# Norm sums of six chunks and six of ten rotations moved to VectorE, and the first modulation rows asked for at once

### What does this kernel compute?

```python
def rmsnorm(x, g, eps=NORM_EPS):
    y = xf * lax.rsqrt(jnp.mean(xf * xf, axis=-1, keepdims=True) + eps)
    return (y * g.astype(jnp.float32)).astype(x.dtype)

def apply_rope(x, cos, sin):
    half = x.shape[-1] // 2
    x1, x2 = xf[..., :half], xf[..., half:]
    out = jnp.concatenate([x1 * cos - x2 * sin, x2 * cos + x1 * sin], axis=-1)
    ...
def first_block(x, c, w_mod, ...):
    sc = jax.nn.silu(c)
    for layer in range(DEPTH):                        # DEPTH = 2
        mod = sc @ w_mod[layer] + b_mod[layer]
        shift1, scale1, gate1, shift2, scale2, gate2 = [m[:, None, :] for m in jnp.split(mod, 6, axis=-1)]
        h = rmsnorm(x, g_attn[layer]) * (1.0 + scale1) + shift1
        o = mixer_layer(h, w_in[layer], w_out[layer], ...)   # ropes of 32 and of 64 rows, three attentions
        x = x + gate1 * o
        h = rmsnorm(x, g_mlp[layer]) * (1.0 + scale2) + shift2
        ...
        x = x + gate2 * ((jax.nn.silu(g) * u) @ w_down[layer])
    return rmsnorm(x, g_final)

def second_block(x, mem, ...):
    h = rms_norm(x, ln1_w[l]);  proj = h @ w_in[l]
    ...                                               # recurrence xr, xg; banded attention q, k, v
    x = x + mixed @ w_out[l]
    h = rms_norm(x, ln2_w[l])
    x = x + memory_cross_attention(h, mem_n, ...)
    h = rms_norm(x, ln3_w[l])
    x = x + hierarchical_moe(h, ...)
    return rms_norm(x, final_norm_w)
```

### What was edited?

In four norms VectorE adds the squares of chunks 0 to 5 into the buffer of the reciprocal, and TensorE sums that buffer and chunks 6 and 7. The six rotations per layer with heads of 64 rows are made by VectorE in four multiplications of 32 rows that write to the other half of the head; the table of sines carries the sign. The eight first chunks of modulation rows have a semaphore each and are requested without waits. The copy of the layer's columns stands ahead of the norm's reciprocal.

```diff
+SUMMED = KD - 2
+TURNED = 4
 def load_first(k):
-    if k >= 5:
-        sp.wait_ge(s["mod_used"], k - 4)
-    sp.dma_start(first_w[:, k, :, :], mod_rows(0, 0, k)).then_inc(s[f"mod_in{k % 5}"], 16)
+    sp.dma_start(first_w[:, k, :, :], mod_rows(0, 0, k)).then_inc(s[f"mod_in{k}"], 16)
...
+            def norm_summed(n):
+
+                pe.wait_ge(s["sq_used"], n * KD + SUMMED)
+                mm(bank[7][:, :], onesD, rs[:, :], start=True, stop=False)
+                for k in range(SUMMED, KD):
+                    norm_chunk(n, k)
...
-                    if h - 1 in ROPE:
+                    if h - 1 in ROPE[:TURNED]:
...
                     proj_half(bank[d % 2], i, j, normed_lo).then_inc(s["tiles_done"], 1)
-                    norm_chunk(2 * l + 1, d - 2)
...
-                norm(2 * l + 1, KD - 2)
+                norm_summed(2 * l + 1)
...
-                if 3 <= h < KD + 3:
-                    norm_chunk(2 * L + 1, h - 3)
+                if h == KD + 3:
+                    norm_summed(2 * L + 1)
...
-            to_x(IN2, 64, 7, normed_lo, arrived)
+            to_x(IN2, 64, normed_lo, arrived)
+            norm_summed(7)
...
+            def sum_square(n, k):
+
+                dve.wait_ge(s["sq_ready"], n * KD + (k + 1))
+                if k == 1:
+                    vec.tensor_tensor(rs[:, :], sq[:, 0, :], sq[:, 1, :], ALU.add).then_inc(s["sq_used"], 2)
+                elif k > 1:
+                    dve.wait_ge(s["sq_used"], n * KD + k)
+                    vec.tensor_tensor(rs[:, :], rs[:, :], sq[:, k % 2, :], ALU.add).then_inc(s["sq_used"], 1)
...
                 with dve.If(l > 0):
                     proj_rest(l, 0)
+                    dve.wait_ge(s["x_updated"], l * 24 + KD)
+                    vec.tensor_copy(pc[:, :].rearrange("p (o c) -> p o c", o=1), pcall[:, bass.ds(l, 1), :])
                     dve.wait_ge(s["std_ready"], 2 * l + 1)
                     vec.reciprocal(rs[:, :], std[:, :]).then_inc(s["rs_ready"], 1)
                 dve.wait_ge(s["rs_ready"], l + 1)
-                link(vec.tensor_copy(pc[:, :].rearrange("p (o c) -> p o c", o=1), pcall[:, bass.ds(l, 1), :]))
...
-                        dve.wait_ge(s["rot_done"], l * len(ROPE) + (r + 1))
-                        link(vec.tensor_tensor(rot[:, r % 2, :], bank[2 + r % 2][:, :], kc[:, si:si + T], ALU.mult))
+                        if r < TURNED:
+                            dve.wait_ge(s["rot_done"], l * TURNED + (r + 1))
+                            link(vec.tensor_tensor(rot[:, r % 2, :], bank[2 + r % 2][:, :], kc[:, si:si + T], ALU.mult))
+                        else:
+                            n = HD // 2
+                            for p in range(0, P, n):
+                                to = p + n if p % HD == 0 else p - n
+                                ins = vec.tensor_tensor(rot[to:to + n, r % 2, :], raw[p:p + n, r % 2, :], kc[p:p + n, si:si + T], ALU.mult)
+                            link(ins)
...
                     add_to_x(d, bank[d % 2], GT1)
+                    if 1 <= d <= SUMMED:
+                        sum_square(2 * l + 1, d - 1)
...
+            sum_square(2 * L + 1, 0)
+            sum_square(2 * L + 1, 1)
             rec_gated(0)
+            sum_square(2 * L + 1, 2)
             proj_rest2(4)
             rec_gated(1)
+            sum_square(2 * L + 1, 3)
             rec_gated(2)
+            sum_square(2 * L + 1, 4)
             proj_rest2(5)
             rec_gated(3)
+            sum_square(2 * L + 1, 5)
...
             def beside_out2(d):
+
+                if 1 <= d <= SUMMED:
+                    sum_square(7, d - 1)
```

More of the change, by code:

```diff
@@ L148 @@
 CH_ATT = sum(3 if job[0] == "A" else 1 for job in JOBS)
-CH_LAYER = 4 + CH_NORM + CH_ROPE * len(ROPE) + N_LOGSIG + CH_ATT + 2 + CH_MLP * FT
+CH_LAYER = 3 + CH_NORM + CH_ROPE * len(ROPE) + N_LOGSIG + CH_ATT + 2 + CH_MLP * FT
 def build(nc, a):
@@ L271, in build @@
         fw = kc[:, 0:D]
-        names = """consts_in tables_in mod_copied x_in rows_in lam_in w6_in fb_in mod_in0 mod_in1 mod_in2 mod_in3 mod_in4
+        names = """consts_in tables_in mod_copied x_in rows_in lam_in w6_in fb_in mod_in0 mod_in1 mod_in2 mod_in3 mod_in4 mod_in5 mod_in6 mod_in7
             mod_rest0 mod_rest1
             w_in0 w_in1 w_in2 w_in3 w_in4 rows_turned cols_copied silu_c lam_exp lam2_abs lam2_exp mod_used
-            next_added mod_next0 mod_next1 mod_next2 mod_next3 mod_turned x_turned x_updated setup_ready rs_ready fin_gain fin_root sq_ready sq_used std_ready hn_ready h_ready
+            next_added mod_turned x_turned x_updated setup_ready rs_ready fin_gain fin_root sq_ready sq_used std_ready hn_ready h_ready
             tiles_done down_done acc_copied rot_done rope_done fz_done z_ready z_abs z_exp decay_ready chain s_done
@@ L406, in load_next @@
                     sp.wait_ge(s["mod_used"], l * MOD_CHUNKS + (MOD_FIRST + MOD_REST + n - 3))
-                sp.dma_start(next_w[:, n % 4, :, :], mod_rows(next_layer(l), 0, n)).then_inc(s[f"mod_next{n % 4}"], 16)
+                sp.dma_start(next_w[:, n % 4, :, :], mod_rows(next_layer(l), 0, n)).then_inc(s[f"mod_in{n % 4}"], 16)
             def slot_free(l, i):
@@ L629, in mod_next @@
             def mod_next(l, n):
-                pe.wait_ge(s[f"mod_next{n % 4}"], 16 * (n // 4 + 1))
+                pe.wait_ge(s[f"mod_in{n % 4}"], 16 * (n // 4 + 2))
                 mod_products(bank[4], next_w[:, n % 4, :, :], n)
@@ L789, in _ @@
             for k in range(KD):
-                pe.wait_ge(s[f"mod_in{k % 5}"], 16 * (k // 5 + 1))
+                pe.wait_ge(s[f"mod_in{k}"], 16)
                 mod_products(bank[0], first_w[:, k, :, :], k)
@@ L822, in _ @@
                             pe.wait_ge(s["rope_done"], l * len(ROPE) + (r - 1))
-                        R = K_RA if h - 1 < 4 else K_RB
-                        mm(bank[2 + r % 2][:, :], kc[:, R:R + P], raw[:, r % 2, :], start=True, stop=True).then_inc(s["rot_done"], 1)
+                        mm(bank[2 + r % 2][:, :], kc[:, K_RA:K_RA + P], raw[:, r % 2, :], start=True, stop=True).then_inc(s["rot_done"], 1)
                     if h == FZ_AT:
@@ L971, in route_chunk, with to_x @@
                 ins.then_inc(s["x_tok_turned"], 1)
-            def to_x(i0, first, n, lo, arrived, chunk=None):
-                if chunk is None:
-                    chunk = lambda k: norm_chunk(n, k)
+            def to_x(i0, first, lo, arrived, chunk=None):
                 for d in range(KD):
@@ L984, in to_x @@
                         proj_half(bank[d % 2], i, j, lo).then_inc(s["tiles_done"], 1)
-                        if d == 2:
-                            chunk(0)
-                        chunk(d - 1)
+                        if chunk is not None:
+                            if d == 2:
+                                chunk(0)
+                            chunk(d - 1)
                     elif d == 0:
                         proj_pair(i, lo, arrived)
-                chunk(KD - 1)
+                if chunk is not None:
+                    chunk(KD - 1)
             def arrived(k):
@@ L1055, in arrived @@
                 pe.wait_ge(s["o_low"], DEPTH * (PAIRS - 2) + (k + 1))
-            to_x(i, 72, 8, lambda k: o_lo[k], arrived, route_chunk)
+            to_x(i, 72, lambda k: o_lo[k], arrived, route_chunk)
             pe.wait_ge(s["logits_out"], 2)
@@ L1709, in _ @@
             vec.tensor_scalar(pc2[:, NPRM2 + CT:NPRM2 + 2 * CT], small[:, 48:52], -8.0, None, ALU.mult)
+            link(vec.tensor_copy(pc[:, :], pcall[:, 0, :]))
             dve.wait_ge(s["std_ready"], 1)
             vec.reciprocal(rs[:, :], std[:, :]).then_inc(s["rs_ready"], 1)
+            def sum_square(n, k):
[5 more added lines that the diff above has]
+                    vec.tensor_tensor(rs[:, :], rs[:, :], sq[:, k % 2, :], ALU.add).then_inc(s["sq_used"], 1)
             def norm_recip(n):
@@ L1836, in _ @@
             dve.wait_ge(s["mod_turned"], 1)
-            link(vec.tensor_tensor(pcall[:, 0, SH1:GT1], pcall[:, 0, SH1:GT1], bank[6][:, 0:2 * KD], ALU.add))
+            link(vec.tensor_tensor(pc[:, SH1:GT1], pc[:, SH1:GT1], bank[6][:, 0:2 * KD], ALU.add))
             CH0 = base[1]
@@ L2290, in constants @@
         k[:, at_c:at_c + T] = np.cos(ang.astype(np.float64))
+        low = p % dim < dim // 2
         k[:, at_s:at_s + T] = np.sin(ang.astype(np.float64))
-        for m in range(P):
-            low = m % dim < dim // 2
-            k[m + dim // 2 if low else m - dim // 2, at_r + m] = -1.0 if low else 1.0
+        if dim == HD:
+            k[:, at_s:at_s + T] *= np.where(low, 1.0, -1.0)[:, None]
+        else:
+            for m in range(P):
+                k[m + dim // 2 if low[m] else m - dim // 2, at_r + m] = -1.0 if low[m] else 1.0
     dist = p[:, None] - np.arange(T)[None, :] + (T - P)
```

### Where does the old version spend its time?

The page is one execution under the profiler, slowest core; times in us unless marked ns, Lnnn a source line. Parts: engine busy times, 40 slices in busy tenths (PEclk is TensorE's granted clock), DMA queues, the critical chain, the costliest instruction groups (busy, mean ns, idle before and its releaser), DMA issues.

```text
span 2510.9 us, 31819 instructions
## 1 busy us (share of the span) xinstructions
PE 2302.8 (92%) x11384; PEld 1579.6 (63%) x11384; DVE 1170.8 (47%) x2263; ACT 855.0 (34%) x1564; POOL 80.7 (3%) x84
## 2 busy tenths in 40 slices
PE   6999999999998999889999999989988799889886
PEld 3766567888886775668888867857865333333332
DVE  5345746534535347745435444864443422323335
ACT  3224733322323225633323244463333121212122
POOL 0000000000000000000000000000000111111110
PEclk8997899999999997999999999999999799999998
DMA  7761044323333640033233322203415599999996
GB/s 264 221 197 53 2 152 134 101 76 105 97 89 101 206 151 18 2 104 98 93 101 101 100 68 80 95 12 101 134 34 215 225 389 388 418 402 398 415 398 263
DMA packets 214549, 414.32 MB, mean 165 GB/s; under 512 B 20951, under 2 KB 177249, under 8 KB 197857
## 3 DMA queue, kind: packets, MB, share of 16 engines
q1 hardware_dynamic: 200833, 398.68, 44.7%
q0 software_dynamic: 11520, 8.43, 1.1%
q10 hardware_dynamic: 2016, 4.81, 0.5%
HBM read 420.24 MB, written 25.17 MB: 177 GB/s over the span
## 4 chain that ended last, share of the span: by engine, by line
PE 78%; DMA 8%; DVE 7%; issue 4%; ACT 3%; SPq 0%; ACTq 0%; DVEq 0%; PEldq 0%; POOLq 0%; PEld 0%
PE bank L729 10%; PE bank L731 9%; PE bank L730 9%; PE bank L657 7%; PE bank L659 6%; PE bank L658 6%; DMA arena<-in_expert_up_w 6%; PE bank L1101 5%; PE bank L1102 3%; PE bank L1110 3%; PE bank L776 2%; PE bank L750 2%; PE bank L637 2%; PE bank L613 2%; PE bank L766 2%
## 5 line engine op out<-in xcount | busy, mean ns | idle before, releaser
L657 PE MATMUL bank<-hT_r,arena_r 128*128 128x512 f32 x704 | 297.7, 423 | 21.3 <-DVE arena_r L1647 11.1
L1101 PE MATMUL bank<-arena,xT 128*64 128x512 f32 x560 | 265.9, 632 | 48.8 <-DMA arena<-in_expert_up_w 34.6
L659 PE MATMUL bank<-hT_r,arena_r 128*128 128x512 f32 x704 | 278.1, 395 | 0.0
L731 PE MATMUL bank<-hT_r,arena_r 128*128 128x512 f32 x704 | 275.5, 391 | 0.0
L1102 PE MATMUL bank<-arena,xT 128*64 128x512 f32 x560 | 266.3, 633 | 0.0
L658 PE MATMUL bank<-arena_r 128*128 128x512 f32 x656 | 259.3, 395 | 0.0
L730 PE MATMUL bank<-arena_r,S_r 128*128 128x512 f32 x528 | 207.3, 393 | 0.0
L2205 DVE TENSOR_TENSOR hT<-hT,bank 64x512 f32<-64x512 f32 x80 | 54.8, 685 | 321.8 <-PE bank L1089 295.5
L1101 PEld LDWEIGHTS bank<-arena,xT 128*64 128x64 f32 x560 | 79.2, 145 | 166.2 <-issue 150.9
L657 PEld LDWEIGHTS bank<-hT_r,arena_r 128*128 128x128 f32 x704 | 134.8, 192 | 76.1 <-issue 19.4
L659 PEld LDWEIGHTS bank<-hT_r,arena_r 128*128 128x128 f32 x704 | 134.3, 191 | 29.7
(11 more groups left out here) (428 smaller groups left out, 4385.5 us busy)
## 6 DMA issues: line engine op xcount, KB each, us to landing
arena<-in_expert_gate_w SPq DMA_DIRECT2D x32, 2048.0 KB
arena<-in_expert_up_w SPq DMA_DIRECT2D x32, 2048.0 KB
arena<-in_expert_down_w SPq DMA_DIRECT2D x32, 2048.0 KB, 14.1
arena<-in_w_up SPq DMA_DIRECT2D x88, 512.0 KB, 5.0
arena<-in_w_in SPq DMA_DIRECT2D x68, 512.0 KB, 6.1
arena<-in_w_mod SPq DMA_DIRECT2D x32, 1024.0 KB, 6.7
arena<-in_w_down SPq DMA_DIRECT2D x40, 512.0 KB, 4.0
S<-in_w_mod SPq DMA_DIRECT2D x16, 1024.0 KB, 5.0
```

What stands on the lines that cost most here:

```text
L657: mm(b[:, :], w_h, hT_r[:, k, :], start=start, stop=False)
L659: return mm(b[:, :], w_l, hT_r[:, k, :], start=False, stop=stop)
L731: return mm(b[:, :], w_slot(arena_r, i, piece)[:, at:at + P], hi, start=False, stop=stop)
L1101: mm(bank[half][gate0:gate0 + SUB, :], x, expert_weights(slot, 0)[:, k, :], start=k == 0, stop=k == KD - 1)
```

### How long did it take before?

| | |
|---|---|
| median of 3 runs | 2513.39 us (2510.89 to 2514.07) |
| the profiled execution | 2512.78 us, its span 2510.9 us |
| TensorE busy | 2302.8 us (92%) |
| VectorE busy | 1170.8 us (47%) |
| ScalarE busy | 855.0 us (34%) |
| chain that ended last, by engine | PE 78%, DMA 8%, DVE 7%, issue 4%, ACT 3% |

### What happened to the run time?

The edit saved 1.5% of the run time.

The changed kernel takes 2475.22 us (median of 4 runs, 2474.32 to 2476.35) against 2513.64 us before (2510.89 to 2514.07): 38.4 us less, ratio 0.985 with a 95% interval of 0.9833 to 0.9867. The forecast was 2484 us with a range of 2475 to 2495: the direction is right, the gain was put at 29.7 us. The profiled executions lie 36.4 us apart (spans 2510.9 and 2474.5 us).

What follows compares the result with a forecast made beforehand. The prediction took TensorE to bound the kernel where the change acts; 10.3 (rotations) + 17.2 (norms) - 1.0 + 2.7 (start) + 0.5 (copy) = 29.7 us saved, giving 2484 us, range 2475 to 2495.

Steps and rivals of the forecast that it cites:

- Rotations, forecast 10.3 us: Input projection, two layers: 12 rotations of 0.86 us each leave TensorE, 10.3 us saved.
- a multiplication of 32 rows takes as long as one of 128: Rotated projection tiles: each 32-row multiplication takes 0.69 us, so VectorE needs about 4.1 us, well inside TensorE's 6.67 us.
- The rival of the forecast: Both layers: 32-row operations several times slower than 0.69 us, ScalarE holds back accumulator copies; about 2525 us; slower given 0.02.
- Start, forecast 3.2 us with the copy: Kernel start: asking at once fills 2.7 us of the DMA hole at 25 to 30 us; copying columns gives 0.5 us.
- The wait for the rows stayed on the chain: Kernel start: the 12.27 us wait for the last modulation rows doesn't vanish, since the bytes stay.
- Norms, forecast 17.2 us less 1.0 us: Four norms go from eight chunks to three: 20 products of 0.86 us saved, 17.2 us, less 1.0 us.
- a tail half a microsecond longer in the second out-projection: Norm of the second out-projection: last three products stand behind the last tile, so its tail grows by half a microsecond.
- The 0.5 us for ScalarE's wait in the second block: Third changed norm: ScalarE must wait for VectorE's convolution before squaring chunk 2, costing 0.5 us.

### Why was the forecast right in kind and too small?

**The main cause.** The change made the kernel 38.4 us faster (2513.64 to 2475.22) mainly because TensorE no longer makes 12 rotations and 20 norm products, unrounded float32 products of 0.86 to 0.905 us each, on a path that TensorE bounds. With such products given back to the changed kernel at the 33 places that the change had emptied (12 and 21, see the norms below), unread and unwaited for, it took 2508.5 us instead of 2475.2. In its trace it stood at the experts' router where the kernel with the changed start alone stood: 4.7 us ahead of the kernel before, that one 4.9, the changed kernel 37.0. No run shows that the additions and 32-row multiplications cost VectorE's side any time. The products' own price is 29.3 us; the start and what the clock may have given are told below.

**Rotations, forecast 10.3 us: right.** A projection tile with a rotation took 7.53 us before and 6.67 us after; the rotations alone on VectorE made the kernel 10.1 us faster. The forecast assumed that a multiplication of 32 rows takes as long as one of 128. It does: four took 2.77 us, 0.69 us each, so a rotated tile cost VectorE 4.2 us of the 6.67 that it has. The rival of the forecast, 32-row operations several times slower that hold back the accumulator copies, fell with that number. The Trainium skill, Vector Engine (DVE) Microarchitecture Reference, section 3.8, says that an operation on 32 partitions can write to any of the four quarters of 32 at no cost. The trace agrees as far as it goes, with 0.69 us for 32 rows written to another quarter and for 128 rows that stay; 32 rows that stay were not run.

**Start, forecast 3.2 us with the copy: right within the scatter.** The hole of the DMA engines (share 0.46 between 25 and 30 us) was filled (1.03), and the first modulation sums were copied out 3.7 us earlier in the changed kernel, 2.6 us with the start alone. The wait for the rows stayed on the chain, 13.27 us long, as the forecast had said; it only starts sooner. The start alone led by 4.9 us at the router, but by itself this part is within the scatter of the runs (2.1 us faster, ratio 0.9992, interval 0.9982 to 1.0002).

**Norms, forecast 17.2 us less 1.0 us: this is the step that failed, in size.** With the norm sums alone changed the kernel took 17.7 us less (interval 14 to 21 us), and its profiled execution, the fastest of its five, led by 22.1 us ahead of the router. By the rows three terms were mis-sized.
- The product costs more than its row on the chain. The forecast took 0.86 us; the distance of two tiles fell from 6.35 to 5.44 us, so it is 0.905 us.
- The count was 20 products with a tail half a microsecond longer in the second out-projection. There the product of chunk 6 had run while chunk 7 was added (0.70 us) and squared (0.64 us), so it wasn't on the path before; six products left the path, not five, and the tail went from 2.54 to 2.59 us. That makes 21 x 0.905 = 19.0 us, an estimate that takes the price of the fourth norm for the other three as well.
- The 0.5 us for ScalarE's wait in the second block was not due. ScalarE did wait for VectorE's first sum, 1.42 us, but it left no mark on the time: from the end of the second changed norm to the end of the third, the kernel with the norm sums alone gained 5.5 us, where five products make 4.5.

Together these terms are 2.8 us (19.0 against 16.2) of the 7.3 us by which the lead at the router passed the forecast (37.0 against 29.7).

The row of that wait, ScalarE's timeline of the kernel after, 1498 to 1525 us:

```profile
1505.17 0.63 ACT L1452 ACTIVATE tmp<-xT 128x512 f32<-128x512 f32 x1 [1.42 <-DVE rs L1723]
```

**What remains, some 4 us of the 37.0.** 10.2 (rotations) + 19.0 (norms) + 3.7 (start) make 32.9. The rest comes and goes at the edges of stages, and the clock of TensorE is large enough to hold it. By the granted clock in the traces, 125.3 us of TensorE's busy time up to the router lay at the lower of its two levels (1.2 of 2.4 GHz) before, and 114.3 us after. Rounded products follow each other at 0.43 us at the lower level and at 0.23 us at the upper one, so as an estimate the 11.0 us are worth some 5 us. With the norm sums alone it was 114.1 us, so part of their 22.1 us is clock; with the rotations alone, the start alone and the products given back it was 121.0, 121.4 and 121.2 us. The products given back thus returned the lower clock too, which fits that they cost more than their 29.3 us. One place is the start of the second out-projection.

The two speeds on the chain of waits, kernel before, 49 to 56 us:

```profile
53.27 0.43 PE bank L659
...
54.80 0.23 PE bank L658
```

In the next two views the granted clock is the third number from the right.

Kernel before, engines by stretch, the first 8 us of that stage:

```profile
1689.80:1693.80 4.00, 3.96 (x9) 3.14 (x10) 3.54 (x6) 2.39 (x4) 0.00 (x0) 0.50 0.02 4
1693.80:1697.80 4.00, 4.00 (x15) 3.22 (x14) 2.29 (x3) 0.77 (x1) 0.00 (x0) 0.76 0.00 0
```

Kernel after, the same 8 us of work:

```profile
1660.70:1664.70 4.00, 3.95 (x12) 3.08 (x13) 3.54 (x6) 2.38 (x4) 0.00 (x0) 0.68 0.00 0
1664.70:1668.70 4.00, 3.74 (x15) 2.76 (x15) 3.41 (x4) 1.29 (x2) 0.00 (x0) 0.90 0.00 0
```

Before, the clock was at the lower level throughout the first 4 us, after it only in part of them (mean 0.68 and 0.90 against 0.50 and 0.76). That makes some 5.9 us at the lower level before and 3.4 us after, worth about 1.2 us; by the end of the first pair of tiles the lead had grown from 29.1 to 30.2 us. With the rotations alone on VectorE, which leaves this norm as it was, the kernel gained 1.2 us in the same stage and 1.5 us in the attention ahead of it, and the second layer's start took 1.3 us back from the whole change. So such pieces don't come with the norm sums alone, and no run here shows what sets them: the change, or the moment at which a stage began. The Trainium skill, TensorE: Matmul & The Clock Gate, section "What's actually happening", says that the number of products at the lower clock differs from run to run of one kernel; the traces show different stretches at the lower clock in different kernels, and runs of one and the same kernel were not laid side by side.

The 38.4 us between the medians and the 36.4 us between the profiled executions differ by less than the 6.9 us over which 21 runs of the kernel before were spread.

### What carries over to other kernels?

Where one engine bounds a stage, price an instruction there by the distance of two neighbouring units of work with and without it, not by its row on the chain: 0.905 us against 0.86. Before counting what leaves the path, see which of the instructions already ran under another wait; they neither count as a gain now nor as a cost later. Work moved to an idle engine cost nothing here, where it fitted between the events that it must keep up with (4.2 us of VectorE in 6.67 us of TensorE). Giving the instructions back with nothing that waits for them shows whether the time was theirs.

### What did the runs show of the hardware?

A float32 product of 128 x 512 stands in the trace as two records and costs a tile of rounded products 0.86 to 0.905 us, while rounded products follow each other at 0.23 us at the upper clock level and at 0.43 us at the lower one. The Trainium skill, FP8 and Floating Point Precision, section "TensorE Precision Notes", gives four passes for a true float32 product; the trace agrees with the ratio (0.86 / 0.23 = 3.7, 0.905 / 0.23 = 3.9). Unexpected was how closely the parts of the change add up in one trace each up to the router (37.2 against 37.0 us), while whole runs of the unchanged kernel differ by up to 6.9 us and the medians of the parts add up to 29.9 us.
